# A decoder layer on one core: the first projection becomes hg_i on x turned without its norm, and the first transfers change their order

## The chip, the cores and the metric

One core of a Trainium2 chip runs the whole program. The metric is the device time of one execution in microseconds (us). TensorE (PE) multiplies and transposes, ScalarE (ACT) reads banks and rounds, VectorE (DVE) does elementwise work, GpSimd (POOL) too, SyncE (SP) issues the transfers.

## The reference

256 rows of x with 1024 columns go through one layer. What matters here:

```
h = rmsnorm(x, g_mix)                 # x * rsqrt(mean(x*x) + eps) * g, a factor per row and a gain per column
proj = h @ w_in                       # 14 blocks of 512 columns
da_q, da_k, da_v, hg_q, hg_f, hg_i, hg_g, ca_q, gates = split(proj)
y_a = diff_attention(da_q, da_k, da_v)
y_b = hgrn2(hg_q, hg_f, hg_i, hg_g)   # gated linear recurrence: f = sigmoid(hg_f), values are hg_i
y_c = cross_attention(ca_q, rmsnorm(mem, g_mem) @ w_mem_kv)
x = x + (sum of gate * (y @ w_branch)) @ w_out
x = x + grouped_moe(rmsnorm(x, g_ffn))   # 16 experts, 2 per row
out = rmsnorm(x, g_final)
```

The factor of the norm belongs to a row of x, so for a projection whose result has the rows of x on the partitions it can be applied to the result as well.

## The kernel before

**Units and jobs.** All weights of the first part come in 21 units of 2 MB (`UNITS`), in a ring of four slots. A unit is one job of PE (the three `w_` branch units are two jobs each). A job has four parts (branch jobs two), one for each chunk of its unit: 128 x 1024 values. `ORDER`, written by `schedule()`, is one list that PE, ACT, DVE and POOL all walk through, each taking its own share in order: after each part comes the split of the chunk four places ahead, then side work (`side_work(job)`, spread over the parts of the following job), and after a job its read.

**Three products for one.** A product in float32 precision is made of three with rounded operands. ACT writes the rounded chunk `w_hi` (L600), POOL or DVE the rest `w_lo` = w − `w_hi` (L397, `split_rest`): POOL for even chunks, DVE for odd ones. The activations are split in the same way: PE transposes them through the banks (L809), ACT rounds each half bank (`round_turned`, L610), DVE subtracts (`rest_turned`, L1209). Units in `TURNED` give their result transposed (12 x 8 = 96 matmuls over 256 columns, L849 to L851), the others (hg_i, hg_g, da_v, mv, gates and more) with x's rows on the partitions (48 matmuls over 512 columns, L857 to L859). A unit of the first kind is cut into chunks by its columns, one of the second kind by its rows, two of eight blocks a chunk.

**The start.** SP issues x (two halves), a gain, the four chunks of hg_f, eight small loads, unit 1, mem, units 2 and 3, and then a unit whenever a slot is free. ACT squares x, DVE takes the root in 12 dependent steps (L1182 to L1189), ACT and DVE scale one half of x each (`norm_tile`, L617 and L1197), PE turns `normed` through banks 0 to 3, and job 0 (hg_f) starts on the first pair of blocks. Side work of the first jobs: mem's squares, its norm, its turning (mem_t, L809), then the levels of the recurrence, hg_p 0 to 8 (PE L885, then DVE L1341 to L1359), one or two for each job from job 2 on.

**After that.** Attention, branches and the output projection run as jobs with side work up to about 300 us; then a router and eight pairs of experts, whose weights come through nine slots (L1098 is their matmul, L499 SP's wait for a slot).

Function by function:

Of the kernel before, what the change touches and what calls it, by code (L numbers as in the profile page):

```python
# [85 lines left out]
UNITS = ["hg_f", "hg_q", "hg_i", "hg_g", "da_q", "da_k", "da_v", "mv", "mk", "ca_q",  # L86
# [100 lines left out]
def build(nc, x_in, mem_in, g_mix, w_in, da_lambda, da_sub_g, lower, out_g, g_mem, w_mem_kv,  # L187
          w_branch, w_out, g_ffn, w_router, router_bias, w_gate, w_up, w_down, g_final, out):
    with ExitStack() as ctx:
# [19 lines left out]
        act_lo = at_("act_lo", 80, KT, SEQ, dt=F32R)  # L209
        w_hi = [at_(f"w_hi{q}", 88 + 4 * q, CHUNK, dt=F32R) for q in range(4)]  # L210
# [73 lines left out]
        ss_x, v_x, y_x, n_x = (small[:, i:i + 2] for i in (0, 2, 4, 6))  # L284
        lam_c, nlam_c = small[:, 8:9], small[:, 9:10]
# [17 lines left out]
        lo_ready = [sem("lo_ready_pool"), sem("lo_ready_dve")]  # L303
# [102 lines left out]
        def _(sp):  # L406
# [10 lines left out]

            for t in range(TT):
# [5 lines left out]
            for q in range(4):  # L424
                part = chunk_of(0, q)[0]
                sp.dma_start(part, w_in_v[:, IN_BLOCK[UNITS[0]], :, q * P:(q + 1) * P])\  # L426
                    .then_inc(first_loaded[q], 16)
# [6 lines left out]
            for dst, src in smalls:  # L434
                sp.dma_start(dst, src, allow_slow_non_contiguous=dst.shape[-1] in (HEADS, KT))\  # L435
                    .then_inc(small_loaded, 16)
            for n, u in enumerate(UNITS[1:], 1):
                if n == 2:
                    sp.dma_start(mem[:, :, :], mem_in.rearrange("b (t p) d -> p (b t) d", p=P))\
                        .then_inc(mem_loaded, 16)  # L440
# [75 lines left out]
        def _(pool):  # L516
# [29 lines left out]
            for q in (0, 2):  # L546
                split_rest(pool, 0, q)
            for what, n, q in ORDER:
                if what == "split" and chunk_no(n, q) % 2 == 0:
# [13 lines left out]
            pool.wait_ge(turned_done, 12)  # L563
# [10 lines left out]
        def _(act):  # L574
# [39 lines left out]
            def norm_tile(src, dst, n):  # L614

                act.wait_ge(root_ready, n)
                act.activation(dst[:, 0, :], src[:, 0, :], ACT.Copy, scale=y_x[:, 0:1])\  # L617
# [12 lines left out]
            act.activation(lam_w[:, 2:4], lam_w[:, 0:2], ACT.Exp).then_inc(lam_exp, 1)  # L630
            act.activation(lb_w[:, 4:8], lb_w[:, 0:4], ACT.Exp).then_inc(lam_exp, 1)
# [6 lines left out]
            copies = {"hg_i": v_hg, "da_q": q_da, "da_k": k_da, "da_v": v_da, "mk": mk_t, "mv": mv, "ca_q": q_ca}  # L638

            def read_job(n):  # L640
# [4 lines left out]
                if u in copies:  # L645
# [19 lines left out]
            for what, n, k in ORDER:  # L665
# [14 lines left out]
                elif what == "side":  # L680
                    kind = n
                    if kind == "mem_squares":
# [5 lines left out]
                    if kind == "mem_t":  # L688
                        act.wait_ge(small_loaded, 16 * 8)
                        for b in range(4):  # L690
                            round_turned(mem_hi, 2 * b, 4 + b, 5 + b, gain_t[1])
                    if kind == "turn_merge":
                        for b in (2 * k, 2 * k + 1):
                            round_turned(act_hi, 2 * b, 4 + b, 9 + b)
# [44 lines left out]
            for b in range(2):  # L739
                round_turned(x2_t, 4 + 2 * b, 6 + b, 15 + b, gain_t[2])  # L740
# [58 lines left out]
        def _(pe):  # L799
# [12 lines left out]
            pe.wait_ge(normed_ready, 2)  # L812
            turn(normed, range(4), 0)

            def job_part(n, q):
# [4 lines left out]
                if q == 0:  # L820
                    if n == 0:
                        pe.wait_ge(rest_read, 2)
# [5 lines left out]
                    if u in ("mv", "mk"):  # L828
                        pe.wait_ge(rest_read, 8)
                    if u in BRANCH and half == 0:  # L830
                        pe.wait_ge(*{0: (day_rest, 2), 1: (hgy_rest, 2), 2: (cao_rest, HEADS)}[BRANCH[u]])
                if u == "w_out0" and q % 2 == 0:
                    pe.wait_ge(rest_read, 10 + q)
# [6 lines left out]
                if u in ("mv", "mk"):  # L840
# [3 lines left out]
                if u in TURNED:  # L844
                    dst = b[q // 2][:, (q % 2) * SEQ:(q % 2 + 1) * SEQ]
                    for k in range(KT):
                        if n == 0 and q == 0 and k % 2 == 0:
                            pe.wait_ge(rest_read, max(2, k // 2 + 1))
# [13 lines left out]
            def hg_p(l):  # L862

                pe.wait_ge(hg_ready, l + 1)
                if l == 0:
                    pe.wait_ge(rest_read, 8)
# [136 lines left out]
            def logits(half):  # L1003
                pe.wait_ge(turned_read, 14 + 2 * half)
# [8 lines left out]
            for what, n, k in ORDER:  # L1013
                if what == "part":
                    job_part(n, k)
                elif what == "side":
                    kind = n
                    if kind == "mem_t":
                        pe.wait_ge(normed_ready, 4)
                        turn(mem_n, range(4, 8), 4)  # L1020
# [147 lines left out]
        def _(dve):  # L1168
# [24 lines left out]
            def norm_tile(src, dst, n):  # L1193

                dve.wait_ge(squares_done, n)
                root(ss_x, v_x, y_x, n_x, D, root_ready)
                dve.tensor_scalar(dst[:, 1, :], src[:, 1, :], y_x[:, 1:2], None, ALU.mult)\  # L1197
# [29 lines left out]
            dve.wait_ge(small_loaded, 16 * 8)  # L1227
            prod = p_da[:, 0, 0:2 * QK].rearrange("p (a q) -> p a q", a=2)
            then(dve.tensor_tensor(prod, lam_in[:, 0:4:2, :], lam_in[:, 1:4:2, :], ALU.mult))
            then(dve.tensor_reduce(lam_w[:, 0:2], prod, AX_X, ALU.add))  # L1230
            dve.tensor_tensor(lb_w[:, 0:4], lower_t[:, :], lower_t[:, :], ALU.subtract).then_inc(lam_ready, 1)
            dve.wait_ge(lam_exp, 2)
            then(dve.tensor_tensor(lam_w[:, 4:5], lam_w[:, 2:3], lam_w[:, 3:4], ALU.subtract))
            then(dve.tensor_scalar(lam_c, lam_w[:, 4:5], LAM_INIT, None, ALU.add))
            then(dve.tensor_scalar(nlam_c, lam_c, -1.0, None, ALU.mult))
            then(dve.reciprocal(lb_w[:, 8:12], lb_w[:, 4:8]))
            then(dve.tensor_tensor(lb_w[:, 12:16], lb_w[:, 4:8], lb_w[:, 8:12], ALU.mult))
            then(dve.tensor_tensor(lb_w[:, 0:4], lb_w[:, 12:16], lb_w[:, 12:16], ALU.subtract))
            then(dve.tensor_scalar(lb_w[:, 4:8], lb_w[:, 0:4], -1.0, 1.0, ALU.mult, ALU.add))
# [88 lines left out]
            def side(kind, k):  # L1328
                if kind == "mem_norm":
                    dve.wait_ge(normed_ready, 2)  # L1330
                    norm_tile(mem, mem_n, 4)
                elif kind == "mem_t":
                    for b in range(4):
                        rest_turned(mem_hi, mem_lo, 2 * b, 4 + b, 5 + b, gain_t[1])
# [76 lines left out]
                elif kind == "turn_merge":  # L1411
                    for b in (2 * k, 2 * k + 1):
                        rest_turned(act_hi, act_lo, 2 * b, 4 + b, 9 + b)
# [20 lines left out]
            for what, n, k in ORDER:  # L1434
                if what == "split" and chunk_no(n, k) % 2 == 1:
# [167 lines left out]
```

## Time and profile before

| what | value |
|---|---|
| three runs | 570.81, 573.65, 926.52 us |
| median | 573.65 us |
| span of the profiled execution, first to last instruction | 569.8 us |
| the profiled execution's own time | not listed apart from the runs; 1.0 us lies between its span and the nearest run |
| PE busy | 534.9 us, 94% of the span |
| DVE, ACT, POOL busy | 235.8, 197.0, 121.3 us |
| mean transfer rate | 263 GB/s |

A busy PE is not PE at its peak: the records of its pipelined matmuls overlap, and its clock has two levels, which a window's PEclk column shows as 1.00 and 0.50. Times in the rows are microseconds from the start of the span.

### The profile page before, as it was taken

To read this page: it belongs to the slowest core of one execution; us is meant where nothing else is said; L and a number is where in the kernel's file an instruction comes from. 1 tells how busy PE (TensorE), PEld (TensorE's weight loads), DVE (VectorE), ACT (ScalarE), POOL (GpSimd) and SP (SyncE) were. 2 spreads that over 40 slices of the span, in tenths; PEclk is the share of its full clock that TensorE was granted. 3 is DMA by queue.
4 is the path that set the end of the run, shared out by engine and by line. 5 is a ranking of instruction groups with operands and counts; after the bars stand their busy time and mean duration, and the time that the engine had idled before them with its cause. 6 is when DMAs were issued, how large, how long until landed. Compare 5 with 4: busy or idle time off the path is not lost.

```text
span 569.8 us, 7334 instructions
## 1 busy us (share of the span) xinstructions
PE 534.9 (94%) x2880; PEld 357.1 (63%) x2880; DVE 235.8 (41%) x422; ACT 197.0 (35%) x313; POOL 121.3 (21%) x77
## 2 busy tenths in 40 slices
PE   2889999999999999999999999999999999999991
PEld 2888899878987888888885544434444434434340
DVE  3466674477666858636636202121212120111114
ACT  6465543442446587654433111101111110202012
POOL 7353433323331344335341000000000000000000
PEclk9989999999999999999998999999999999999996
DMA  8799444534344544467669899999999999999802
GB/s 222 245 387 352 148 148 147 159 138 148 116 145 149 182 148 148 147 222 246 229 230 390 314 364 344 386 386 387 386 386 386 387 387 387 387 387 387 323 0 78
DMA packets 80546, 149.71 MB, mean 263 GB/s; under 512 B 6912, under 2 KB 11392, under 8 KB 80512
## 3 DMA queue, kind: packets, MB, share of 16 engines
q1 hardware_dynamic: 80224, 148.21, 72.4%
q10 hardware_dynamic: 288, 1.05, 0.5%
q8 instruction: 21, 0.34, 0.3%
q14 instruction: 13, 0.11, 0.1%
HBM read 148.20 MB, written 1.05 MB: 262 GB/s over the span
## 4 chain that ended last, share of the span: by engine, by line
PE 83%; DVE 6%; ACT 4%; SPq 3%; DMA 2%; issue 1%; POOL 0%; DVEq 0%; ACTq 0%
PE bank L1098 30%; PE bank L857 8%; PE bank L859 8%; PE bank L858 8%; PE bank L1080 6%; PE bank L1146 5%; PE bank L849 3%; PE bank L850 3%; PE bank L851 3%; PE bank L885 2%; DMA slot<-in_w_in_dram 2%; SPq L435 1%; SPq L426 1%; ACT w_hi L600 1%; ACT picked L759 1%
## 5 line engine op out<-in xcount | busy, mean ns | idle before, releaser
L397 POOL TENSOR_TENSOR w_lo<-slot,w_hi 128x1024 fp32r<-128x1024 f32 x42 | 106.3, 2531 | 171.8 <-ACT w_hi L600 171.8
L600 ACT ACTIVATE w_hi<-slot 128x1024 fp32r<-128x1024 f32 x84 | 88.1, 1058 | 97.2 <-PE bank L859 61.1
L1098 PE MATMUL bank<-slot,picked 128*64 128x512 f32 x448 | 111.6, 594 | 0.0
L397 DVE TENSOR_TENSOR w_lo<-slot,w_hi 128x1024 fp32r<-128x1024 f32 x42 | 62.9, 1502 | 47.2 <-ACT w_hi L600 46.6
L857 PE MATMUL bank<-w_hi,act_hi 128*128 128x512 f32 x176 | 71.2, 404 | 0.0
L1098 PEld LDWEIGHTS bank<-slot,picked 128*64 128x64 f32 x448 | 35.6, 137 | 55.7 <-issue 55.6
L859 PE MATMUL bank<-w_hi,act_lo 128*128 128x512 f32 x176 | 68.8, 391 | 0.0
L858 PE MATMUL bank<-w_lo,act_hi 128*128 128x512 f32 x176 | 68.6, 390 | 0.0
L1098 PE MATMUL bank<-slot,a_t 128*64 128x512 f32 x256 | 58.5, 598 | 4.3 <-ACT a_t L769 4.3
L1536 DVE TENSOR_TENSOR x<-x,bank 128x512 f32<-128x512 f32 x32 | 22.0, 687 | 85.8 <-PE bank L1146 85.8
L849 PE MATMUL bank<-act_hi,w_hi 128*128 128x256 f32 x160 | 46.6, 292 | 3.9 <-POOL w_lo L397 3.3
L850 PE MATMUL bank<-act_lo,w_hi 128*128 128x256 f32 x160 | 46.0, 287 | 0.0
L851 PE MATMUL bank<-act_hi,w_lo 128*128 128x256 f32 x160 | 45.9, 287 | 0.0
L1080 PEld LDWEIGHTS bank<-hot_s,xn 128*128 128x128 f32 x288 | 33.5, 191 | 13.4 <-issue 13.3
L1098 PEld LDWEIGHTS bank<-slot,a_t 128*64 128x64 f32 x256 | 17.0, 136 | 39.6 <-issue 35.0
L759 ACT ACTIVATE picked<-bank 128x512 f32<-128x512 f32 x18 | 10.8, 597 | 84.5 <-PE bank L1080 84.5
L859 PEld LDWEIGHTS bank<-w_hi,act_lo 128*128 128x128 f32 x176 | 33.0, 188 | 7.2
L857 PEld LDWEIGHTS bank<-w_hi,act_hi 128*128 128x128 f32 x176 | 33.1, 188 | 6.5 <-issue 0.3
L858 PEld LDWEIGHTS bank<-w_lo,act_hi 128*128 128x128 f32 x176 | 33.1, 188 | 6.3
L1080 PE MATMUL bank<-hot_s,xn 128*128 128x128 f32 x288 | 36.6, 281 | 0.0
L849 PEld LDWEIGHTS bank<-act_hi,w_hi 128*128 128x128 f32 x160 | 31.4, 196 | 4.8 <-ACT w_hi L600 3.5
L775 ACT ACTIVATE down_s<-bank 128x512 f32<-128x512 f32 x16 | 9.6, 597 | 67.4 <-PE bank L1098 67.4
(240 smaller groups left out, 707.4 us busy)
## 6 DMA issues: line engine op xcount, KB each, us to landing
slot<-in_w_exp_gate_dram SPq DMA_DIRECT2D x32, 1024.0 KB, 14.2
slot<-in_w_exp_down_dram SPq DMA_DIRECT2D x32, 1024.0 KB, 14.2
slot<-in_w_in_dram SPq DMA_DIRECT2D x13, 2048.0 KB, 9.1
slot<-in_w_exp_up_dram SPq DMA_DIRECT2D x24, 1024.0 KB, 13.4
slot_half<-in_w_exp_up_dram SPq DMA_DIRECT2D x8, 1024.0 KB, 14.4
slot<-in_w_branch_dram SPq DMA_DIRECT2D x3, 2048.0 KB, 8.1
slot<-in_w_mem_kv_dram SPq DMA_DIRECT2D x2, 2048.0 KB, 7.8
slot<-in_w_out_dram SPq DMA_DIRECT2D x2, 2048.0 KB, 7.8
```

The source lines that it names most:

```text
L397: eng.tensor_tensor(w_lo[g % 4][:, :].rearrange(as_, n=width), src, w_hi[g % 4][:, :].bitcast(F32).rearrange(as_, n=width), ALU.subtract)\
L600: act.activation(w_hi[g % 4][:, :].rearrange(as_, n=width), src, ACT.Copy).then_inc(hi_ready, 1)
L849: pe.matmul(dst, hi[:, k, :], x_hi[:, k, :], start=(k == 0), stop=False)
L850: pe.matmul(dst, hi[:, k, :], x_lo[:, k, :], start=False, stop=False)
L851: last = pe.matmul(dst, lo[:, k, :], x_hi[:, k, :], start=False, stop=(k == KT - 1))
L857: pe.matmul(b[t][:, :], t_hi, hi[:, i, :], start=(k == 0), stop=False)
L858: pe.matmul(b[t][:, :], t_hi, lo[:, i, :], start=False, stop=False)
L859: last = pe.matmul(b[t][:, :], t_lo, hi[:, i, :], start=False, stop=(k == kn - 1))
L1080: last = pe.matmul(bank[6 + c][:, (k % 4) * P:(k % 4 + 1) * P], xn[:, t, k * P:(k + 1) * P], hot_s[:, t, :], start=(t == 0), stop=(t == TT ...
L1098: last = pe.matmul(b[e * SLOTS:(e + 1) * SLOTS, :], lhs[:, k, e * SLOTS:(e + 1) * SLOTS], ws[e][:, i, :], start=(k == 0), stop=(k == kn - 1))
L1146: pe.matmul(bank[4 + t][:, :], hot_t[:, t * P:(t + 1) * P], down_s[:, c * 512:(c + 1) * 512], start=True, stop=True)\
L1536: dve.tensor_tensor(x[:, t, cols], x[:, t, cols], bank[4 + t][:, :], ALU.add)\
```

## The change

hg_i becomes job 0 (before: hg_f, hg_q, hg_i; now hg_i, hg_f, hg_q). It runs on `raw_hi` and `raw_lo`, the turned x times the column gain, without the factor of the norm; ACT applies that factor when it reads job 0. The normalised x is turned as side work `turn_x` behind job 0's part 2, through banks 4 to 7; job 1 waits for all eight blocks of it. SP issues the first chunk ahead of x, the other three behind the gain, and the eight small loads behind unit 1. The chunks have two blocks of rows each now. DVE makes the rests of the even chunks and POOL those of the odd ones. The lambda step becomes side work of job 0. The recurrence levels start one job later, with levels 2 and 3 in one job. mem's norm has a factor of its own (`y_m`). The counts of the semaphores move along.

```
-UNITS = ["hg_f", "hg_q", "hg_i", "hg_g", "da_q", ...
+UNITS = ["hg_i", "hg_f", "hg_q", "hg_g", "da_q", ...
-HG_STEPS = [[0], [1], [2], [3], [4, 5], [6, 7], [8]]
+HG_STEPS = [[0], [1], [2, 3], [4, 5], [6, 7], [8]]
 def side_work(job):
     if job == 0:
-        work.append(("mem_squares", 0))
+        work += [("lambda", 0), ("mem_squares", 0)]
-    if 2 <= job <= 8:
-        work += [("hg_p", level) for level in HG_STEPS[job - 2]]
+    if 3 <= job <= 8:
+        work += [("hg_p", level) for level in HG_STEPS[job - 3]]
 def schedule():
             order += [("side", *w) for w in beside[q * share:(q + 1) * share]]
+            if (n, q) == (0, 2):
+                order.append(("side", "turn_x", 0))
...
+        raw_hi = at_("raw_hi", 148, KT, SEQ, dt=F32R)
+        raw_lo = at_("raw_lo", 164, KT, SEQ, dt=F32R)
-        lo_ready = [sem("lo_ready_pool"), sem("lo_ready_dve")]
+        lo_ready = [sem("lo_ready_dve"), sem("lo_ready_pool")]
# SP
+            load_first(0)
             for t in range(TT):
                 sp.dma_start(x[:, t, :], ...)
             sp.dma_start(gains[0][0], gains[0][1], ...)
-            for q in range(4):
-                sp.dma_start(part, w_in_v[:, IN_BLOCK[UNITS[0]], :, q * P:(q + 1) * P])
+            for q in range(1, 4):
+                load_first(q)      # w_in_v[:, IN_BLOCK[UNITS[0]], 2 * q:2 * q + 2, :]
-            for dst, src in smalls:
-                sp.dma_start(dst, src, ...)
             for n, u in enumerate(UNITS[1:], 1):
                 if n == 2:
+                    for small_dst, small_src in smalls:
+                        sp.dma_start(small_dst, small_src, ...)
                     sp.dma_start(mem[:, :, :], ...)
# POOL
-            for q in (0, 2):
+            for q in (1, 3):
                 split_rest(pool, 0, q)
# ACT
+            split_chunk(0, 0)
+            act.wait_ge(gains_loaded, 16)
+            round_turned(raw_hi, 0, 4, 1, gain_t[0])
+            round_turned(raw_hi, 2, 5, 2, gain_t[0])
+            split_chunk(0, 1)
+            round_turned(raw_hi, 4, 6, 3, gain_t[0])
+            round_turned(raw_hi, 6, 7, 4, gain_t[0])
+            split_chunk(0, 2)
             squares(x, x_loaded)
-            split_chunk(0, 0)
+            split_chunk(0, 3)
             norm_tile(x, normed, 1)
-            split_chunk(0, 1)
-            act.wait_ge(gains_loaded, 16)
-            for b in range(4):
-                round_turned(act_hi, 2 * b, b, b + 1, gain_t[0])
-            split_chunk(0, 2)
-            split_chunk(0, 3)
-            act.wait_ge(lam_ready, 1)
...
+                if u == "hg_i":
+                    for i, d in enumerate(halves(flat(v_hg))):
+                        last = act.activation(d, b[i][:, :], ACT.Copy, scale=y_x[:, i:i + 1])
...
+                    if kind == "turn_x":
+                        for b in range(4):
+                            round_turned(act_hi, 2 * b, 4 + b, 5 + b, gain_t[0])
# PE
-            pe.wait_ge(normed_ready, 2)
-            turn(normed, range(4), 0)
+            for t in range(TT):
+                pe.wait_ge(x_loaded[t], 16)
+            turn(x, range(4, 8), 4)
                 if q == 0:
-                    if n == 0:
-                        pe.wait_ge(rest_read, 2)
+                    if n == 1:
+                        pe.wait_ge(rest_read, 8)
+                if n == 0:
+                    pe.wait_ge(rest_read, q + 1)
+                    if kind == "turn_x":
+                        pe.wait_ge(normed_ready, 2)
+                        pe.wait_ge(rest_read, 4)
+                        turn(normed, range(4, 8), 4)
# DVE
+            split_rest(dve, 0, 0)
+            dve.wait_ge(gains_loaded, 16)
+            rest_turned(raw_hi, raw_lo, 0, 4, 1, gain_t[0])
+            rest_turned(raw_hi, raw_lo, 2, 5, 2, gain_t[0])
+            rest_turned(raw_hi, raw_lo, 4, 6, 3, gain_t[0])
+            rest_turned(raw_hi, raw_lo, 6, 7, 4, gain_t[0])
+            split_rest(dve, 0, 2)
             norm_tile(x, normed, 2)
-            for b in range(4):
-                rest_turned(act_hi, act_lo, 2 * b, b, b + 1, gain_t[0])
-            split_rest(dve, 0, 1)
-            split_rest(dve, 0, 3)
+                if kind == "turn_x":
+                    for b in range(4):
+                        rest_turned(act_hi, act_lo, 2 * b, 4 + b, 5 + b, gain_t[0])
             for what, n, k in ORDER:
-                if what == "split" and chunk_no(n, k) % 2 == 1:
+                if what == "split" and chunk_no(n, k) % 2 == 0:
                     split_rest(dve, n, k)
```

## Rows read from the trace of the kernel before

**Rows 1.** The page's part 2: busy tenths of PE in 40 equal slices.
```profile
PE   2889999999999999999999999999999999999991
```

**Rows 2.** PE's waits: line, releaser: us in total, times, longest.
```profile
PE bank L809 <- ACT normed L617: 11.1, 1, 11.1
...
PE bank L849 <- POOL w_lo L397: 3.3, 1, 3.3
...
PE bank L885 <- DVE mem_lo L1209: 0.8, 1, 0.8
```

**Rows 3.** The chain in order of time, at job 1: start, us, what.
```profile
30.38 0.36 PE bank L849
```

**Rows 4.** Windows: busy PE, PEld, DVE, ACT, POOL, then PEclk, DMA, GB/s.
```profile
30.40:43.40 13.00, 13.00 (x96) 13.00 (x97) 7.45 (x8) 7.98 (x11) 7.00 (x3) 0.87 1.05 387
```

**Rows 5.** SP's waits from 300 us on.
```profile
SPq L499 <- PE bank L1098: 94.5, 41, 10.2
```

**Rows 6.** ACT's timeline up to 33 us: start, us, instruction, idle before and releaser.
```profile
5.68 1.06 ACT L585 ACTIVATE tmp<-x 128x1024 f32<-128x1024 f32 x1 [0.32 <-DMA x<-in_x_dram]
...
8.23 1.06 ACT L600 ACTIVATE w_hi<-slot 128x1024 fp32r<-128x1024 f32 x1 [1.40 <-DMA slot<-in_w_in_dram]
...
17.37 1.28 ACT L630 ACT_TABLE_LOAD   x1
...
26.75 3.90 ACT L600 ACTIVATE w_hi<-slot 128x1024 fp32r<-128x1024 f32 x4 [4.32 <-DMA slot<-in_w_in_dram]
```

**Rows 7.** Windows, with the columns of rows 4, while the queue is full.
```profile
25.00:50.00 25.00, 21.69 (x143) 20.41 (x142) 13.36 (x11) 15.59 (x20) 12.75 (x5) 0.93 1.05 388
```

**Rows 8.** PE's timeline: the transposes of x and of mem.
```profile
11.05 3.49 PE L809 MATMUL bank<-ident,normed 128*128 128x128 f32 x16 [11.05 <-ACT normed L617]
...
57.08 1.91 PE L809 MATMUL bank<-ident,mem_n 128*128 128x128 f32 x16
```

**Rows 9.** ACT's timeline from 35 to 63 us.
```profile
36.93 1.04 ACT L585 ACTIVATE tmp<-mem 128x1024 f32<-128x1024 f32 x1
...
39.28 1.06 ACT L600 ACTIVATE w_hi<-slot 128x1024 fp32r<-128x1024 f32 x1
...
52.51 1.15 ACT L617 ACTIVATE mem_n<-mem,small 128x1024 f32<-128x1024 f32 x1 [4.85 <-DVEq L1191]
...
58.31 3.03 ACT L610 ACTIVATE mem_hi<-bank,small 128x256 fp32r<-128x256 f32 x8
```

**Rows 10.** PE's groups by form, 43.4 to 57.0 us; one of three alike.
```profile
L857 PE MATMUL bank<-w_hi,act_hi 128*128 128x512 f32 x20 | 7.8, 390 | 0.0
```

**Rows 11.** POOL's timeline up to 19 us.
```profile
10.70 2.36 POOL L397 TENSOR_TENSOR w_lo<-slot,w_hi 128x1024 fp32r<-128x1024 f32 x1
```

**Rows 12.** DVE's timeline from 44 to 63 us.
```profile
48.09 2.16 DVE L1182 TENSOR_SCALAR small<-small 128x2 f32<-128x2 f32 x1
...
52.46 0.75 DVE L1197 TENSOR_SCALAR mem_n<-mem,small 128x1024 f32<-128x1024 f32 x1
54.65 1.23 DVE L397 TENSOR_TENSOR w_lo<-slot,w_hi 128x1024 fp32r<-128x1024 f32 x1 [1.43 <-ACT w_hi L600]
...
59.18 3.23 DVE L1209 SCALAR_TENSOR_TENSOR mem_lo<-bank,small,mem_hi 128x256 fp32r<-128x256 f32 x8
```

**Rows 13.** POOL's timeline from 44 to 63 us.
```profile
47.74 2.49 POOL L397 TENSOR_TENSOR w_lo<-slot,w_hi 128x1024 fp32r<-128x1024 f32 x1 [3.37 <-ACT w_hi L600]
...
58.50 2.99 POOL L397 TENSOR_TENSOR w_lo<-slot,w_hi 128x1024 fp32r<-128x1024 f32 x1 [0.37 <-ACT w_hi L600]
```

**Rows 14.** DVE's timeline from 26 to 34 us.
```profile
28.85 5.79 DVE L397 TENSOR_TENSOR w_lo<-slot,w_hi 128x1024 fp32r<-128x1024 f32 x2 [5.04 <-ACT w_hi L600]
```

**Rows 15.** POOL's timeline from 26 to 36 us.
```profile
27.88 5.68 POOL L397 TENSOR_TENSOR w_lo<-slot,w_hi 128x1024 fp32r<-128x1024 f32 x2 [6.93 <-ACT w_hi L600]
```

**Rows 16.** PE's timeline from 110 to 136 us: what waited.
```profile
117.08 2.00 PE L885 MATMUL bank<-qp_t,ks_t 128*128 128x64 f32 x16 [0.47 <-DVEq L1356]
134.14 2.00 PE L885 MATMUL bank<-qp_t,ks_t 128*128 128x64 f32 x16 [0.90 <-DVEq L1356]
```

More of the change, by code:

```diff
@@ L284, in build @@
         ss_x, v_x, y_x, n_x = (small[:, i:i + 2] for i in (0, 2, 4, 6))
+        y_m = small[:, 86:88]
         lam_c, nlam_c = small[:, 8:9], small[:, 9:10]
@@ L416, in wait_split, with load_first @@
                 sp.wait_ge(lo_ready[1], g // 2 + 1)
+            def load_first(q):
+                part = chunk_of(0, q)[0]
+                sp.dma_start(part, w_in_v[:, IN_BLOCK[UNITS[0]], 2 * q:2 * q + 2, :])\
+                    .then_inc(first_loaded[q], 16)
+            load_first(0)
             for t in range(TT):
@@ L544, in _ @@
                 .then_inc(consts_made, 1)
-            for q in (0, 2):
+            for q in (1, 3):
                 split_rest(pool, 0, q)
             for what, n, q in ORDER:
-                if what == "split" and chunk_no(n, q) % 2 == 0:
+                if what == "split" and chunk_no(n, q) % 2 == 1:
                     split_rest(pool, n, q)
@@ L561, in _ @@
             pool.memset(route, 0.0).then_inc(consts_made, 1)
-            pool.wait_ge(turned_done, 12)
+            pool.wait_ge(turned_done, 16)
             pool.wait_ge(gffn_loaded, 16)
@@ L616, in norm_tile @@
                 act.wait_ge(root_ready, n)
-                act.activation(dst[:, 0, :], src[:, 0, :], ACT.Copy, scale=y_x[:, 0:1])\
+                scale = y_x if n == 1 else y_m
+                act.activation(dst[:, 0, :], src[:, 0, :], ACT.Copy, scale=scale[:, 0:1])\
                     .then_inc(normed_ready, 1)
+            split_chunk(0, 0)
[6 more added lines that the diff above has]
+            split_chunk(0, 2)
             squares(x, x_loaded)
-            split_chunk(0, 0)
+            split_chunk(0, 3)
             norm_tile(x, normed, 1)
-            split_chunk(0, 1)
-            act.wait_ge(gains_loaded, 16)
-            for b in range(4):
-                round_turned(act_hi, 2 * b, b, b + 1, gain_t[0])
-            split_chunk(0, 2)
-            split_chunk(0, 3)
-            act.wait_ge(lam_ready, 1)
-            act.activation(lam_w[:, 2:4], lam_w[:, 0:2], ACT.Exp).then_inc(lam_exp, 1)
-            act.activation(lb_w[:, 4:8], lb_w[:, 0:4], ACT.Exp).then_inc(lam_exp, 1)
             def halves(dst):
@@ L681, in _ @@
                     kind = n
+                    if kind == "turn_x":
+                        for b in range(4):
+                            round_turned(act_hi, 2 * b, 4 + b, 5 + b, gain_t[0])
+                    if kind == "lambda":
+                        act.wait_ge(lam_ready, 1)
+                        act.activation(lam_w[:, 2:4], lam_w[:, 0:2], ACT.Exp).then_inc(lam_exp, 1)
+                        act.activation(lb_w[:, 4:8], lb_w[:, 0:4], ACT.Exp).then_inc(lam_exp, 1)
                     if kind == "mem_squares":
@@ L839, in job_part @@
                 x_hi, x_lo, kn = act_hi, act_lo, KT
-                if u in ("mv", "mk"):
+                if n == 0:
+                    x_hi, x_lo = raw_hi, raw_lo
+                elif u in ("mv", "mk"):
                     x_hi, x_lo = mem_hi, mem_lo
@@ L865, in hg_p @@
                 if l == 0:
-                    pe.wait_ge(rest_read, 8)
+                    pe.wait_ge(rest_read, 12)
                 else:
@@ L1003, in logits @@
             def logits(half):
-                pe.wait_ge(turned_read, 14 + 2 * half)
+                pe.wait_ge(turned_read, 18 + 2 * half)
                 for t in range(TT):
@@ L1195, in norm_tile @@
                 dve.wait_ge(squares_done, n)
-                root(ss_x, v_x, y_x, n_x, D, root_ready)
-                dve.tensor_scalar(dst[:, 1, :], src[:, 1, :], y_x[:, 1:2], None, ALU.mult)\
+                scale = y_x if n == 2 else y_m
+                root(ss_x, v_x, scale, n_x, D, root_ready)
+                dve.tensor_scalar(dst[:, 1, :], src[:, 1, :], scale[:, 1:2], None, ALU.mult)\
                     .then_inc(normed_ready, 1)
@@ L1230, in _ @@
[L1230 to L1236, printed above, removed]
@@ new lines, in _, with make_lambda @@
+            rest_turned(raw_hi, raw_lo, 6, 7, 4, gain_t[0])
+            split_rest(dve, 0, 2)
+            norm_tile(x, normed, 2)
+            def make_lambda():
+                dve.wait_ge(small_loaded, 16 * 8)
+                prod = p_da[:, 0, 0:2 * QK].rearrange("p (a q) -> p a q", a=2)
+                then(dve.tensor_tensor(prod, lam_in[:, 0:4:2, :], lam_in[:, 1:4:2, :], ALU.mult))
+                then(dve.tensor_reduce(lam_w[:, 0:2], prod, AX_X, ALU.add))
+                dve.tensor_tensor(lb_w[:, 0:4], lower_t[:, :], lower_t[:, :], ALU.subtract).then_inc(lam_ready, 1)
+                dve.wait_ge(lam_exp, 2)
+                then(dve.tensor_tensor(lam_w[:, 4:5], lam_w[:, 2:3], lam_w[:, 3:4], ALU.subtract))
+                then(dve.tensor_scalar(lam_c, lam_w[:, 4:5], LAM_INIT, None, ALU.add))
+                then(dve.tensor_scalar(nlam_c, lam_c, -1.0, None, ALU.mult))
+                then(dve.reciprocal(lb_w[:, 8:12], lb_w[:, 4:8]))
+                then(dve.tensor_tensor(lb_w[:, 12:16], lb_w[:, 4:8], lb_w[:, 8:12], ALU.mult))
+                then(dve.tensor_tensor(lb_w[:, 0:4], lb_w[:, 12:16], lb_w[:, 12:16], ALU.subtract))
+                then(dve.tensor_scalar(lb_w[:, 4:8], lb_w[:, 0:4], -1.0, 1.0, ALU.mult, ALU.add))
@@ L1328, in side @@
             def side(kind, k):
-                if kind == "mem_norm":
+                if kind == "turn_x":
+                    for b in range(4):
+                        rest_turned(act_hi, act_lo, 2 * b, 4 + b, 5 + b, gain_t[0])
+                elif kind == "lambda":
+                    make_lambda()
+                elif kind == "mem_norm":
                     dve.wait_ge(normed_ready, 2)
@@ L1412, in side @@
                     for b in (2 * k, 2 * k + 1):
-                        rest_turned(act_hi, act_lo, 2 * b, 4 + b, 9 + b)
+                        rest_turned(act_hi, act_lo, 2 * b, 4 + b, 13 + b)
                 elif kind in ("hg_y", "da_y"):
```

40 lines of the change are left out of this document (15 added, 25 removed).

## The prediction, made before the change was built or run

> **What bounds the kernel now.** TensorE (PE) sets the end. Read the page's busy row first [rows 1]: from the second slice on PE is busy in nine tenths or more, so time can only be won where PE stands still or runs slowly. The list of PE's waits [rows 2] says where that is in the part that the change touches: 11.1 us until the normalised x can be turned, 3.3 us ahead of job 1, 0.8 us ahead of the first recurrence products (hg_p). All other waits of the list are far behind. The chain, whose piece of that time is in [rows 3], tells what the 3.3 us wait for: the load of the second unit lands at 26.75 [rows 6], ScalarE (ACT) rounds its first chunk, GpSimd (POOL) makes the rest from 27.88 on [rows 15], and job 1 starts at 30.38. The windows [rows 4] show a second cost of that stop: with the stop over, the clock's mean over job 1 is 0.87, so of its 13.0 us some 13.0 x 0.13 = 1.7 us went at the lower of the two levels (1.2 instead of 2.4 GHz).
>
> From job 1 on PE has hardly a hole, and in the experts' stage SyncE (SP) waits 94.5 us for PE to free slots [rows 5], so the weights are ahead of PE there. What job 1 wins or loses at its start is therefore found again at the end, one for one. The sum needs three things: when job 1 starts, at what clock it runs, and what the moved recurrence steps do.
>
> **Part 1: the first transfers.** The first weight chunk (512 KB) goes ahead of x. x's second half lands at 5.68 now [rows 6]; 512 KB at the 388 GB/s of a full queue [rows 7] are 1.35 us, so I take 6.9 (bounds: 5.7, were it free, and 8.2, when the first chunk lands today behind x and a gain [rows 6]). The second unit's 2 MB are issued behind the four chunks and no longer behind eight small loads: 0.5 + 1 + 1.5 + 2 MB at that rate are done near 17, against 26.75. So the load leaves the path; ACT will come to it only after 21. The small loads, mem and the third unit come later in the queue; 2 + 1 + 0.4 MB more end near 29, and the third unit is wanted when job 1's first part is over (after 33). That costs nothing; uncovered it would be up to the 3.3 us that such a stop costs now.
>
> **Part 2: job 0 without the norm.** PE turns x at 6.9; sixteen transposes take 3.49 us as cold as they are now [rows 8]. ACT needs 0.4 us for each half bank, or 3.03 for eight [rows 9], 0.97 for a chunk (3.90 for four [rows 6]), 2.3 for the squares (36.93 to 39.28) and 1.15 for its half of the norm [rows 9]. The first four transposes and their hand-over take it to 8.1. Its order gives: two banks 8.1 to 9.7, chunk 1 to 10.7, two banks to 12.3, chunk 2 to 13.3, squares to 15.6, chunk 3 to 16.6. VectorE (DVE) starts the root at 15.65. A part of this job is 12 wide matmuls, 2.73 us (60 of them fill 43.4 to 57.08 [rows 8, 10]). POOL has its constants done at 10.7 [rows 11], about 1 us later if DVE's new first rest stands in between; its rest of chunk 1 ends near 14. Parts 0 to 2 then run from 10.5 to about 19.5. So job 0 begins 4.5 us earlier than today.
>
> **Part 3: the norm and its turning, which now set job 1.** Job 1 waits for all eight halves of the normalised x. The root is 12 short dependent DVE operations, 0.2 us each (the last eleven of today's root of mem fill 50.25 to 52.46), 2.4 in all [rows 12]. But POOL's rest of chunk 3 starts at 16.65, in the middle of them. The rows show what that does. In that same root the first operation, two elements a partition, takes 2.16 us [rows 12]; it ends when POOL's rest, begun at 47.74, ends [rows 13]. And where both engines make rests, DVE's two take 5.79 us instead of 2 x 1.23 [rows 12, 14], POOL's two 5.68 instead of 2 x 2.36 [rows 11, 15]: they go one after the other. DVE's rounding rests that read a bank, though, keep their 3.23 us for eight [rows 12] with POOL's work beside them [rows 13].
>
> The Trainium skill (SBUF — State Buffer, Who interferes with whom) has this as an exclusive lock: a DVE operation with two inputs in SBUF, or in a two-port mode, and a GpSimd operation that reads SBUF hold the shared port for a whole instruction, and the later one waits. It speaks against this change, which puts POOL's rest of 2.4 us beside the root; the trace agrees (2.16 us for two elements). By this rule the sum is the one below; if the short steps of the root kept the port from POOL, it would be that of rival (a).
>
> So the root does five steps, waits until 19.0 and ends at 20.45; ACT's half of the norm ends at 21.65. PE turns it (1.91 us warm [rows 8]) and does part 3 from 23.6 to 26.4. ACT, however, has the chunks 4, 5 and 6 of job 1 ahead of the turned banks in its queue: 21.65 to 24.6; then eight halves to 27.65. DVE makes the rest of chunk 4 (to 23.95), POOL then holds the port with chunk 5 until 26.3, and DVE's rest of chunk 6, which stands ahead of the turned rests in its queue, ends at 27.5. Eight turned rests of 3.23 end at 30.75, and PE follows 0.15 later: **job 1 starts at 30.9, against 30.38: +0.5 us.** The stop ahead of it is 4.5 us instead of 3.3, with another releaser. I leave the clock's loss at 1.7 us as it is.
>
> **Part 4: what moves behind it.** The lambda step goes from ahead of job 0's read into job 1: its table load (1.28 us [rows 6]) and two small activations on ACT delay chunk 9 to about 39.4, POOL's rest to 41.8; job 2 wants it near 46.7. Hidden; if it were not, 1.5 us. The scaled copy of job 0's result is an activation as before. The rests change engines: the last chunk of a job now goes to POOL, 2.4 instead of 1.2 us after ACT's 1.1, 3.5 us into a job that wants it after three parts, 8.2; hidden, and SP's slot waits, which take both engines' rests, come at most 1.2 us later, under the slack of [rows 5].
>
> hg_p level 0 goes from behind job 3's first part to behind job 4's. The 0.8 us that it waited for mem's rests are gone, since these are done when PE comes to it: −0.8 us. Levels 2 and 3 now share job 6, one part (2.73 us) apart, as 4 and 5, 6 and 7 do today, where PE waited 0.47 and 0.90 [rows 16]. DVE has a rest of 1.2 us ahead of level 2 as well, but no POOL rest on top of it: I take 0.4 (bounds 0 and 0.9). The 0.47 shrinks, since POOL's rest moves away from there: −0.3.
>
> **The sum.** +0.5 −0.8 +0.4 −0.3 = −0.2 us. The profiled span is 569.8; the nearest run, 570.81, is 1.0 above it and the median, 573.65, 3.8. The third run, 926.52, is no guide. I lay the sum on the middle of the two ordinary runs, 572.2: **572 us**, with 569.5 to 574.5 for this case alone, since each collision of DVE and POOL is worth up to 2.4 us. Against the median of 573.65 that is 0.3% less; about 2% (11.5 us) is what a measurement of this kernel can tell from no change.
>
> **Rivals.**
> (a) The collisions don't happen: POOL's rest of chunk 3 comes outside the root and chunk 5 does not hold up chunk 6. Then the root ends at 18.05, ACT's norm at 19.25, three chunks at 22.15, eight halves at 25.2, the rests 1.1 later [rows 9, 12] at 26.3, and job 1 starts at 26.5: −3.9, −0.8 and +0.1, or 567.6; if the short stop then leaves the clock up, 566. For it: small timing shifts move POOL against DVE. Against it: 1.0 us between the start of the root and POOL's is fixed by ACT's queue (chunk 3 right behind the squares), and POOL is free by then.
> (b) Slower than before: the stop ahead of job 1 grows and takes the clock with it. The price is one us for each us of job 1's start behind 31.2, where the 0.7 won later is used up, and 1.7 more if the lower clock comes for a second stretch such as that of [rows 4]. With job 1 at 32 and both stretches: +1.6 −0.7 +1.7 = 2.6, 574.8. For it: the stop is 1.2 us longer by my sum, and DVE's queue has two rests and four rounds in a row, each of which POOL can hold up. Against it: the rounding rests read a bank and aren't held.
> (c) The change doesn't do what it says: job 0 does not start early, because x comes late behind the chunk, or a gain does, and the whole chain shifts by 1.3 us more (x at 8.2): 573.3. This ends inside the first case's range.
>
> **How the numbers follow.** The forecast 0.60, (a) 0.20, (b) 0.13, (c) 0.07. The range takes in (a) with both its values less a spread of the runs below, and (b) with half that spread above: 566 to 577. For over 2% faster nearly all that PE loses up to job 1 (11.1 + 3.3 + 1.7) would have to go, though the norm still stands ahead of job 1: 0.02. For over 2% slower a stop of 11 us more would be needed: 0.03. Within 2%: 0.95.
>
> **What would show it.** In the changed kernel's PE waits: the first one 7 us instead of 11.1; one of 1 to 2.5 us ahead of the second turning; one of about 4.5 us ahead of job 1, released by DVE's act_lo and no longer by POOL's w_lo; none ahead of hg_p level 0. In DVE's timeline: an operation of the root of about 2.4 us, and a w_lo of about 2.5 right ahead of the eight act_lo. If job 1 starts near 26.5, (a) holds; if the clock's mean in job 1 is below 0.8, (b). I would be wrong outright if the later jobs, with the rests on swapped engines, show PE waits of several us that the trace of before does not have.

## The result: 2.2% slower, and the profile after

The changed kernel takes 586.1 us (median of 4 runs, 585.61 to 587.31); the kernel before, among the same runs, 573.35. The ratio is 1.0216 (95% interval 1.0191 to 1.0241), so the change costs 12.75 us. The forecast was 572, within 566 to 577. The profiled execution took 586.26 us, with a span of 584.5 (569.8 before) and a mean granted clock of 0.977 (0.986). The two spans are 14.7 us apart, 2 us more than the medians: 569.8 is shorter than every span of that kernel measured beside the experiments (570.2 to 574.6).

The page's part 2 of the changed kernel, PE's busy tenths in 40 slices, answers to [rows 1]:

```profile
PE   4689999996997999999899999999999999999991
```

The first three slices have 4, 6 and 8 where 2, 8 and 8 stood. But the tenth (131.5 to 146 us) has a 6, the thirteenth a 7 and the twentieth an 8, where there were nines. So the loss is not at the start, to which nearly all of the prediction looked. The list of PE's waits of the changed kernel (line, releaser: us in total, times, longest) answers to [rows 2]:

```profile
PE bank L830 <- DMA x<-in_x_dram: 8.0, 1, 8.0
PE bank L909 <- DVEq L1395: 4.9, 2, 4.7
...
PE bank L873 <- DVE act_lo L1239: 4.0, 1, 4.0
PE bank L830 <- ACT normed L629: 2.1, 1, 2.1
PE bank L1005 <- DVE merged L1307: 2.1, 1, 2.1
PE bank L950 <- DVE o_da L1442: 1.9, 1, 1.9
...
PE bank L881 <- DVE act_lo L1234: 0.6, 1, 0.6
```

The 8.0, 2.1 and 4.0 are the opening, near the forecast's 7, 1 to 2.5 and 4.5. The 4.7 (ahead of hg_p level 7, 0.90 before [rows 16]), the 2.1 ahead of turn_merge, the 1.9 and the 0.6 belong to later jobs. The largest of them in PE's timeline of the changed kernel:

```profile
138.21 3.67 PE L909 MATMUL bank<-qp_t,ks_t 128*128 128x64 f32 x16 [4.71 <-DVEq L1395]
```

The second part of the loss is a lower clock, in the windows of the changed kernel (busy time of PE, PEld, DVE, ACT and POOL, then PEclk, DMA share, GB/s); the first answers to [rows 4]:

```profile
30.90:43.50 12.60, 12.56 (x92) 12.56 (x93) 5.22 (x12) 6.84 (x10) 2.86 (x2) 0.86 1.05 387
...
138.00:146.00 8.00, 7.79 (x42) 7.66 (x42) 3.54 (x7) 0.00 (x0) 0.00 (x0) 0.59 0.19 71
283.00:290.00 7.00, 6.17 (x24) 5.20 (x25) 4.00 (x6) 1.57 (x3) 0.00 (x0) 0.76 0.00 0
```

Job 1 runs at 0.86 (0.87 before). Behind the 4.7 us stop the clock is 0.59, behind the 2.1 us stop at turn_merge 0.76; the kernel before runs the same work (134 to 142 and 272 to 279 us) at 1.00. Followed along PE's timeline, the changed kernel is behind by:

| at the start of | after, us | before, us | behind, us | what came in between |
|---|---|---|---|---|
| job 1 | 30.94 | 30.38 | 0.56 | the opening |
| hg_p level 6 | 128.69 | 128.42 | 0.27 | mem_lo wait gone |
| hg_p level 7 | 138.21 | 134.14 | 4.07 | wait 4.71, was 0.90 |
| da_s 1 | 145.94 | 138.99 | 6.95 | lower clock |
| the product behind da_t | 190.36 | 181.27 | 9.09 | o_da wait 1.95 |
| turn_merge | 283.83 | 272.08 | 11.75 | merged wait 2.12 |
| second turn_merge | 291.99 | 278.64 | 13.35 | lower clock |
| the router's logits | 319.74 | 305.41 | 14.33 | act_lo wait 0.6 |
| the end of the span | 584.5 | 569.8 | 14.7 | |

Of 14.7 us, new waits make 3.8 + 1.95 + 2.12 + 0.6 = 8.5, the lower clock behind two of them 2.9 + 1.6 = 4.5, and all that lies ahead of level 6, 0.3. The table leaves 1.4 unplaced.

What are PE's releasers late for? DVE's timeline of the changed kernel, ahead of level 7 and in the merge (start, us, instruction, count):

```profile
129.94 2.86 DVE L1437 SCALAR_TENSOR_TENSOR p_da<-p_da,small 128x128 f32<-128x128 f32 x2
132.73 1.21 DVE L402 TENSOR_TENSOR w_lo<-slot,w_hi 128x1024 fp32r<-128x1024 f32 x1
133.86 0.68 DVE L1390 TENSOR_TENSOR pm<-bank,masks 128x512 f32<-128x512 f32 x1
...
134.67 0.68 DVE L1286 TENSOR_TENSOR qp_t<-qp_t,tot 128x512 f32<-128x512 f32 x1
135.27 2.83 DVE L1287 TENSOR_TENSOR ks_t<-ks_t,tot 128x512 f32<-128x512 f32 x1
...
280.77 2.92 DVE L1307 TENSOR_TENSOR merged<-merged,tmp 128x1024 f32<-128x1024 f32 x1
```

and POOL's of the same kernel:

```profile
129.87 2.39 POOL L402 TENSOR_TENSOR w_lo<-slot,w_hi 128x1024 fp32r<-128x1024 f32 x1 [8.92 <-ACT w_hi L611]
134.74 2.81 POOL L402 TENSOR_TENSOR w_lo<-slot,w_hi 128x1024 fp32r<-128x1024 f32 x1 [2.47 <-ACT w_hi L611]
...
280.23 2.37 POOL L402 TENSOR_TENSOR w_lo<-slot,w_hi 128x1024 fp32r<-128x1024 f32 x1 [3.04 <-ACT w_hi L611]
```

DVE's steps on p_da, ks_t and merged end 0.5, 0.55 and 1.1 us behind the end of a POOL rest that lies on them (132.26, 137.55, 282.60), a little less than each takes by itself (0.75, 0.68, 1.23, below). The same steps in the kernel before:

```profile
128.56 0.75 DVE L1398 SCALAR_TENSOR_TENSOR p_da<-p_da,small 128x128 f32<-128x128 f32 x2
...
133.35 0.68 DVE L1253 TENSOR_TENSOR ks_t<-ks_t,tot 128x512 f32<-128x512 f32 x1
...
270.71 1.23 DVE L1273 TENSOR_TENSOR merged<-merged,tmp 128x1024 f32<-128x1024 f32 x1
```

There POOL's rest ran from 267.87 for 2.40 us, so it was over 0.4 us ahead of that merged step. Now POOL has the neighbouring chunk, and its rest lies on the step, and on the two merged steps before it as well (3.36 us from 269.48, 2.94 from 275.33).

### The profile page after: what moved, and what is told of

Its sections match the earlier page's. It is cut to its first block, busy times and chain, and to the rows that moved or that the text cites. A ratio compares the mean times of both kernels' runs of the same rounds, so it can differ in the third digit from the quotient of the medians.

```text
span 584.5 us, 7384 instructions
## 1 busy us (share of the span) xinstructions
PE 542.3 (93%) x2896; PEld 362.5 (62%) x2896; DVE 251.9 (43%) x430; ACT 199.9 (34%) x321; POOL 120.8 (21%) x77
## 3 DMA queue, kind: packets, MB, share of 16 engines
q10 hardware_dynamic: 288, 1.05, 0.4%
HBM read 148.20 MB, written 1.05 MB: 255 GB/s over the span
## 4 chain that ended last, share of the span: by engine, by line
PE 79%; DVE 12%; ACT 5%; issue 2%; DMA 1%; SPq 0%; DVEq 0%; ACTq 0%
PE bank L1127 29%; PE bank L881 7%; PE bank L883 7%; PE bank L882 7%; PE bank L1109 6%; PE bank L1175 5%; PE bank L873 4%; PE bank L874 4%; PE bank L875 4%; PE bank L909 2%; DVE w_lo L402 2%; ACT w_hi L611 2%; DVE merged L1307 2%; DMA x<-in_x_dram 1%; ACT picked L780 1%
## 5 line engine op out<-in xcount | busy, mean ns | idle before, releaser
L402 DVE TENSOR_TENSOR w_lo<-slot,w_hi 128x1024 fp32r<-128x1024 f32 x42 | 55.9, 1330 | 60.0 <-ACT w_hi L611 59.3
L881 PE MATMUL bank<-w_hi,act_hi 128*128 128x512 f32 x160 | 65.2, 407 | 0.6 <-DVE act_lo L1234 0.6
L883 PE MATMUL bank<-w_hi,act_lo 128*128 128x512 f32 x160 | 62.6, 391 | 0.0
L882 PE MATMUL bank<-w_lo,act_hi 128*128 128x512 f32 x160 | 62.4, 390 | 0.0
L881 PEld LDWEIGHTS bank<-w_hi,act_hi 128*128 128x128 f32 x160 | 30.1, 188 | 6.9 <-DVE act_lo L1234 1.0
L883 PEld LDWEIGHTS bank<-w_hi,act_lo 128*128 128x128 f32 x160 | 30.0, 188 | 6.7
L882 PEld LDWEIGHTS bank<-w_lo,act_hi 128*128 128x128 f32 x160 | 30.1, 188 | 5.7
```

Source lines behind the costliest of these rows:

```text
L402: eng.tensor_tensor(w_lo[g % 4][:, :].rearrange(as_, n=width), src, w_hi[g % 4][:, :].bitcast(F32).rearrange(as_, n=width), ALU.subtract)\
L881: pe.matmul(b[t][:, :], t_hi, hi[:, i, :], start=(k == 0), stop=False)
L882: pe.matmul(b[t][:, :], t_hi, lo[:, i, :], start=False, stop=False)
L883: last = pe.matmul(b[t][:, :], t_lo, hi[:, i, :], start=False, stop=(k == kn - 1))
```

## Experiments

Three theories. P: the swapped rests put POOL's 2.4 us operations beside DVE's steps with both inputs in SBUF, and those stand still until POOL's operation ends. Q: DVE's own rests are now of other chunks and stand ahead of side steps in its queue. L (rival): the recurrence levels, moved by one job, collide by themselves.

**The swap alone.** The kernel before, with the owners of the rests exchanged from chunk 4 on (semaphores counted for each owner):

```diff
+        def on_dve(g):
+            return g % 2 == (1 if g < 4 else 0)
```

> The kernel before with one part of the change alone: from chunk 4 on VectorE makes the rests of the even chunks and GpSimd those of the odd ones; order of units, transfers and recurrence levels stay as before. Theory P (the swapped rests put GpSimd's 2.4 us operations beside VectorE's steps with both inputs in SBUF, which then stand still): 12 to 16 us slower, near 586, with a wait of PE of some 4 us ahead of a late recurrence level, 2 us in the attention heads and 2 us ahead of turning the merged branches. Theory L (the recurrence levels that start a job later, two of them in one job, cost the time): 573, no change. Theory Q (it is not the port but VectorE's own rests, which now stand ahead of the side steps in its queue): as P for this run.

591.65 us, ratio 1.0307 (1.0278 to 1.0336): +18.0, more than the 12 to 16 expected. Its PE waits:

```profile
PE bank L893 <- DVEq L1364: 4.7, 1, 4.7
...
PE bank L989 <- DVE merged L1281: 4.2, 2, 2.1
...
PE bank L893 <- DVE mem_lo L1217: 2.5, 1, 2.5
PE bank L934 <- DVE o_da L1411: 1.9, 1, 1.9
```

The three large new waits of the changed kernel (4.7, 2.1 and 1.9) are all here without a single other part of the change. It costs 5.3 us more than the whole change: the merged step is caught twice (2.1 more), and the wait for mem's rests, 0.8 in [rows 2] and gone in the change, is 2.5. These make 4.6 of the 5.3; the lower clock behind them (0.94 on average from 50 to 80 us) and what the rest of the change gains are not in that sum.

**The swap taken back.** The changed kernel, with the owners of before from chunk 4 on (the first four stay as changed):

```diff
+        def on_dve(g):
+            return g % 2 == (0 if g < 4 else 1)
```

> The changed kernel with the rests put back from chunk 4 on: VectorE the odd chunks, GpSimd the even ones; everything else of the change stays. Theories P and Q: the late waits go, 571 to 574. Theory L: 586, no change against the changed kernel.

570.78 us, ratio 0.9955 (0.9923 to 0.9987): 2.8 us faster than before. The PE waits left:

```profile
PE bank L881 <- DVE act_lo L1247: 2.9, 1, 2.9
...
PE bank L917 <- DVEq L1403: 2.0, 3, 0.9
```

No merged, no o_da; level 7 waits 0.90 as before. Job 1 starts at 29.66 and runs at a clock of 1.00, so that hg_p level 0 starts at 68.34 against 71.10 in the changed kernel. So the swap of the rests costs 15.6 us in the changed kernel, and the rest of the change gains.

**The levels alone.** The kernel before with

```diff
-HG_STEPS = [[0], [1], [2], [3], [4, 5], [6, 7], [8]]
+HG_STEPS = [[0], [1], [2, 3], [4, 5], [6, 7], [8]]
-    if 2 <= job <= 8:
-        work += [("hg_p", level) for level in HG_STEPS[job - 2]]
+    if 3 <= job <= 8:
+        work += [("hg_p", level) for level in HG_STEPS[job - 3]]
```

> The kernel before with the recurrence levels alone moved as in the change: level 0 a job later, levels 2 and 3 in one job. Theories P and Q: 572 to 574, with 0.8 us of PE's wait ahead of level 0 gone and about 0.4 us ahead of level 3 new. Theory L: 12 us or more slower, near 586.

574.21 us, ratio 0.9998 (0.9982 to 1.0015): no difference. L falls. Two of its PE waits:

```profile
PE bank L849 <- POOL w_lo L397: 4.9, 1, 4.9
...
PE bank L885 <- DVEq L1356: 2.0, 3, 0.9
```

The three of the second line are 0.67, 0.47 and 0.90; the 0.8 for mem's rests is gone. What the move wins there it gives back in the first (0.67), and in this profile the stop ahead of job 1 is longer than in [rows 2], and the clock behind level 7's 0.90 is 0.79 from 138 to 146 us.

**Short rests on POOL.** The changed kernel; from chunk 32 on POOL computes 8 of the 1024 columns of each of its rests, so most of the rest of those chunks is not computed and the products read what an earlier chunk left there. Owners, order and waits stay:

```diff
+            if g % 2 == 1 and g >= 32:
+                eng.tensor_tensor(w_lo[g % 4][:, 0:8], src[:, 0, 0:8],
+                                  w_hi[g % 4][:, 0:8].bitcast(F32), ALU.subtract)...
+                return
```

> The changed kernel, in which GpSimd makes only 8 of 1024 columns of each of its rests from chunk 32 on (the rest of those chunks is left out of the products), so that it holds nothing for 2.4 us, while VectorE's queue is the same as in the changed kernel. Theory P: VectorE's late steps of 2.8 to 3.4 us come back to 0.7 to 1.3 and the three late waits of PE nearly vanish, 572 to 575. Theory Q: VectorE's order is the same, so 583 to 586. Theory L: 584 to 586.

577.56 us, ratio 1.0068 (1.0047 to 1.0089): +3.95 instead of +12.75. This is neither P's forecast (572 to 575) nor Q's (583 to 586). DVE's steps have their old durations, its timeline says:

```profile
130.84 0.74 DVE L1441 SCALAR_TENSOR_TENSOR p_da<-p_da,small 128x128 f32<-128x128 f32 x2
132.63 1.23 DVE L406 TENSOR_TENSOR w_lo<-slot,w_hi 128x1024 fp32r<-128x1024 f32 x1 [1.05 <-ACT w_hi L615]
...
135.19 0.68 DVE L1291 TENSOR_TENSOR ks_t<-ks_t,tot 128x512 f32<-128x512 f32 x1
...
281.43 1.23 DVE L1311 TENSOR_TENSOR merged<-merged,tmp 128x1024 f32<-128x1024 f32 x1
```

with 0.74, 0.68 and 1.23 us for 2.86, 2.83 and 2.92. That is P, shown by itself. PE still waits:

```profile
PE bank L954 <- DVE o_da L1446: 1.9, 1, 1.9
...
PE bank L913 <- DVEq L1399: 1.8, 2, 1.6
```

and that is Q. DVE's rest at 132.63 waited 1.05 us for ACT's rounding, with the recurrence's steps queued behind it, and so level 7 waits 1.6 and not 0.90. The 4.71 of the changed kernel add up: POOL held p_da 2.1 us, of which the 1.05 were idle anyway, and ks_t 2.15; 1.6 + 1.05 + 2.15 = 4.8. The o_da copy stands behind a DVE rest of 1.23 that waits for ACT's rounding, in DVE's timeline of the changed kernel:

```profile
187.78 1.23 DVE L402 TENSOR_TENSOR w_lo<-slot,w_hi 128x1024 fp32r<-128x1024 f32 x1 [0.76 <-ACT w_hi L611]
```

With POOL's rests short DVE comes there earlier and waits 2.86 for the same rounding; the rest in that place of the kernel before (177.89 us) did not wait. P therefore has 3.1 of the 4.71, the merged and the last act_lo wait (2.1 + 0.6) and both stretches of lower clock (4.5), 10.3 in all; Q has 0.7 + 1.95 = 2.6.

By the medians 8.8 came back. The two profiles, 8.0 us of span apart, have the missing part at two places that the edit does not touch. Job 1 ran at a mean clock of 0.74 and 0.83 in the windows 26 to 34 and 34 to 42 us, where the changed kernel has 0.87 and 0.92, and hg_p level 0 starts 0.9 us later (72.00 against 71.10). From the router's product of p_da and p_da_t to the end of the span it is 258.7 us and not 257.0, with a clock of 0.79 instead of 1.00 in the first 8 us. 10.3 − 0.9 − 1.7 = 7.7, near the 8.0. (A wait of 1.9 us for p_da ahead of that product, 0.2 in the changed kernel, is no loss: the product starts 7.7 us behind the logits in both.) With the 2.8 us that the second experiment wins ahead of level 0, P and Q make 15.7, about the 15.6 of the whole step back.

**By places.** The changed kernel with the owners of before for chunks 32 to 39 only (`1 if 32 <= g < 40 else 0` in the rule of the second experiment), and from chunk 40 on only (`1 if g >= 40 else 0`):

> The changed kernel with the rests put back for chunks 32 to 39 alone (VectorE the odd, GpSimd the even), the eight chunks whose rests fall around recurrence levels 6 and 7. If the loss sits at single places where a GpSimd rest meets a VectorE step (theory P): the 4.7 us wait of PE at 138 us shrinks to 0.9 to 1.6 and the lower clock behind it (2.9 us lost) goes, 578 to 582; the waits in the attention heads and at the merged branches stay. If the swap costs evenly with the number of swapped rests: 8 of 80 chunks, 1 to 2 us, 584 to 586.

> The changed kernel with the rests put back from chunk 40 on only. Theory P by places: the 4.7 us wait and the clock behind it stay (7 us), the 2.0 us at o_da, the 2.1 and 0.6 us at the merged branches and the clock's 1.4 us there go: 578 to 581. Evenly by number (44 of 80 chunks): also about 578 to 580; then the PE waits tell: by places the 4.7 us wait is still there at full size.

580.41 us (1.012, 1.0101 to 1.0139) and 577.91 (1.0065, 1.0044 to 1.0086): +6.5 and +4.0 against the kernel before of these runs, 573.95. Of the first, the PE waits that are left:

```profile
PE bank L1013 <- DVE merged L1315: 2.1, 1, 2.1
...
PE bank L958 <- DVE o_da L1450: 1.9, 1, 1.9
PE bank L917 <- DVEq L1403: 1.6, 3, 0.9
```

and of the second:

```profile
PE bank L917 <- DVEq L1403: 4.9, 2, 4.7
```

Each takes away the waits of its own chunks and leaves the others'. The gains, 6.3 and 8.8 us, make 15.1 of the 15.6 that the whole step back gave. The first one's 6.3 is not level 7 alone: job 1's clock (1.00 in its window 26 to 34 us, 0.87 in the changed kernel) helps, so that level 0 starts 1.8 us earlier (69.27), and a lower clock behind the o_da wait, which the changed kernel does not have (0.79 from 182 to 190 us), takes 1.6 us back.

**The root kept clear.** With the rests back, POOL's rest of chunk 3 still lies on the norm's root. The second experiment's kernel with ACT's order turned:

```diff
             squares(x, x_loaded)
+            norm_tile(x, normed, 1)
             split_chunk(0, 3)
-            norm_tile(x, normed, 1)
```

> The changed kernel with the rests put back from chunk 4 on (570.8 us) and, in ScalarE's queue, the norm of x ahead of the split of chunk 3, so that GpSimd's rest of chunk 3 comes behind the root. If GpSimd's operation holds up the root (one of its 12 steps took 2.4 us): all steps take 0.2 us, the normalised x is there near 20.0 instead of 22.0, PE's 2.1 us wait ahead of its turning nearly goes, and job 1 starts about 1 us earlier, near 28.7: 569.5 to 570.5. If the long step had another cause, it stays and job 1 starts at 29.7 or later: 571 or more.

568.23 us, ratio 0.9912 (0.9891 to 0.9933), against 573.95. In DVE's timeline, the step of the root that took 2.34 us in the changed kernel, and the operation behind the root:

```profile
17.52 0.16 DVE L1224 TENSOR_TENSOR small<-small 128x2 f32<-128x2 f32 x1
...
18.70 0.75 DVE L1235 TENSOR_SCALAR normed<-x,small 128x1024 f32<-128x1024 f32 x1
```

No step of the root takes over 0.17 us, and PE turns the normalised x at 20.01 without a wait. ACT now rounds chunk 3 later, and PE waits for it:

```profile
PE bank L889 <- POOL w_lo L410: 1.5, 1, 1.5
PE bank L881 <- DVE act_lo L1247: 1.3, 1, 1.3
```

Job 1 starts at 27.78, against 30.94 in the changed kernel and 29.66 with the rests back alone. That part 3 would wait had not been expected; the gain is larger than expected all the same.

**The turning first.** The same, with ACT and DVE taking the turned banks of the normalised x ahead of the chunks 5 and 6, by an order of their own:

```diff
+        turn_at = ORDER.index(("side", "turn_x", 0))
+        early = ORDER[:turn_at] + ORDER[turn_at + 1:]
+        early.insert(early.index(("split", 1, 1)), ("side", "turn_x", 0))
-            for what, n, k in ORDER:
+            for what, n, k in early:
```

> e7_root_clear and, on ScalarE and VectorE alone, the turning of the normalised x ahead of the splits of chunks 5 and 6. If job 1 waits for the turned rests only because those splits stand ahead of them in the queue: the rests end near 26, job 1 starts at 26 to 27 instead of 29.7, PE's stop ahead of it is under 1 us: 566.5 to 568.5. If then chunk 5 comes late for job 1's second part, a new wait of 1 to 2 us appears there: 569 to 570.

567.99 us, ratio 0.9901 (0.9885 to 0.9917). Job 1 follows job 0 without a stop, at 26.58; part 3 of job 0 now waits for the rests:

```profile
PE bank L892 <- DVE act_lo L1250: 1.5, 1, 1.5
```

Job 1's start is 1.2 us earlier and the time only 0.2 shorter, less than the intervals can tell. In the profiles 0.6 us of the lead is lost where PE turns mem: 1.1 us ahead at its start (52.55 against 53.67), 0.5 ahead at the product behind it (54.84 against 55.34), with a wait of 0.33 for a rest of DVE. Both versions beat the kernel before, by 0.9 and 1.0%, and the changed one by 3%.

## Why the prediction was wrong

**Right: what bounds the kernel, and the opening (Parts 1 to 3).** PE sets the end, and what PE lost in the middle was there at the end (14.33 at the logits, 14.7 in the span). Job 1 starts at 30.94 (forecast 30.9), behind a stop of 4.0 us (4.5) released by DVE's act_lo; the wait ahead of the turning is 2.1 (1 to 2.5). x came at 8.0 and not 6.9, inside the bounds, and DVE began the root at 16.44 and not 15.65; the steps behind took a little less than their terms and made that up, so that 30.94 fits so closely is in part luck. The collision is where the sum had it, in DVE's timeline of the changed kernel:

```profile
17.64 2.34 DVE L1216 TENSOR_TENSOR small<-small 128x2 f32<-128x2 f32 x1
...
25.08 2.67 DVE L402 TENSOR_TENSOR w_lo<-slot,w_hi 128x1024 fp32r<-128x1024 f32 x1 [0.68 <-ACT w_hi L611]
27.67 3.21 DVE L1239 SCALAR_TENSOR_TENSOR act_lo<-bank,small,act_hi 128x256 fp32r<-128x256 f32 x8
```

The root's step of two elements takes 2.34 us beside POOL's rest of chunk 3 (17.58, 2.39 long), and DVE's rest ahead of the eight roundings 2.67, as forecast. Rival (a) needed this not to happen; with the root kept clear, and the owners put back, job 1 starts at 27.78. Rival (b)'s longer stop did not come. Its second stretch of lower clock stayed away in the changed kernel's profile by luck: the run with the owners back from chunk 40 on has the same job 1, behind the same stop of 4.0 us, and ran it at 0.73 and 0.84 in the windows 26 to 34 and 34 to 42 us.

**Right, with sizes: the recurrence's level 0.** Its 0.8 us are gone. The step at levels 2 and 3, forecast at 0.4, waits 0.24 in the changed kernel and 0.67 with the owners of before; the 0.47 went away wholly (forecast −0.3). These terms together are off by 0.3.

**Wrong: Part 4, "The rests change engines".** The prediction put it at nothing: POOL's 2.4 us come in time for PE, which wants the chunk 8.2 us into the job; "hidden". That is true and answers the wrong question. No PE wait of a later job in the changed kernel's list is for a rest of POOL; they are for DVE's steps, which a rest of POOL held up (2.86, 2.83 and 2.92 us for 0.75, 0.68 and 1.23) or which stood behind a rest of DVE (o_da). The step was priced as two engines with work of their own, though Part 3 had just used the row that denies it [rows 12, 13] for the root. The Trainium skill (SBUF — State Buffer, Who interferes with whom), which Part 3 weighed, says that a DVE instruction with two inputs in SBUF contends with a GpSimd instruction that reads SBUF, and the three durations here agree with it: each step ends 0.5 to 1.1 us behind POOL's rest.

The cover named there, 8.2 us until PE wants the chunk, was that of the rests and not that of DVE's side steps: hg_p level 7 waited 0.90 before [rows 16], so it had no slack at all; turn_merge had next to none, since PE took up the merged step 0.14 us behind its end before (272.08 against 271.94). Owners put back, 15.6 us go (second experiment); with POOL's operations short and all else kept, 8.8. Part 4's second error follows from the first: it looked for POOL's rests only at levels 2 to 5 and left the 0.90 of level 7 as it was, which became 4.71.

**Not in the sum: the clock behind the new stops.** The prediction charged the lower clock only to job 1. It came twice more, behind 4.71 and behind 2.12 us of waiting, 4.5 us in all. The ten profiles bear out that these stretches go with the waits. From 130 to 150 us the mean clock is 0.83 in the three with the 4.7 us wait (the changed kernel, the swap alone, the owners back from 40), 0.91 in the levels alone and 1.00 in the other six; from 270 to 300 us it is 0.90 to 0.94 in the three with a merged wait (the changed kernel, the swap alone, the owners back for 32 to 39) and 1.00 in the other seven. The prediction's last test, waits of several us in the later jobs, is what the profile shows.

**Open.** P and Q are shown in kind. Their sizes, 10.3 and 2.6 us, come from one profile each and leave 1.4 of the span's 14.7 unplaced. Why the stop ahead of job 1, 4.0 us in all three, was followed by more time at the lower clock with POOL's short rests and with the owners back from chunk 40 on than in the changed kernel is not known. Their code differs only from chunks 32 and 40 on, which points to a difference between executions and not to the edits.

## What to carry to other kernels

Work that moves from one engine to another is priced twice: whether it is ready in time, and what it does to the other engine's steps at its new place, one by one, those first that PE has waited for before. A collision found at one place of the kernel is looked for at every place where the change puts the same pair side by side, and a stop of PE is booked with the clock behind it. When a change loses, its parts are worth splitting: here the owners of the rests from chunk 4 on cost 15.6 us, and all other parts together gain 0.5%.

## What the runs showed of the hardware that was not expected

- The length of a stop alone does not say what the clock does next. Stops of 2.9, 1.3 and (the turning first) 1.5 us in the opening left it at 1.00; 4.0 us were followed by 0.86 over the next 12.6 in the changed kernel and by more lost time with the short rests; 2.1 us at turn_merge by 0.76 over 7 us. The same stop went both ways: behind 1.95 us for o_da the next 8 us had 1.00 in the changed kernel and 0.79 with the owners back for chunks 32 to 39, and behind level 7's 0.90 us the kernel before had 1.00 and the levels alone 0.79.
- DVE's eight rounding steps that read a bank took 3.21 us from 27.67 in the changed kernel while POOL made a rest from 28.97 for 2.36, and 3.23 in [rows 12] beside POOL's of [rows 13]; in the kernel before they took 3.23 from 13.20 with no rest of POOL until 16.48. They were not held, though their other input lies in SBUF.
- POOL's rests are held too: three in a row behind a clear root ran 8.05 us from 20.98 instead of 3 x 2.4 = 7.2, with a rest of DVE among them (22.83, 1.60 long).
